# Interleaving two halves of the gated-recurrence head loop and moving three elementwise operations to GpSimd

**Trace summary.** How to read it: one execution, slowest core, us unless ns; L and a number is a source line. 1 busy time by engine, 2 the same in 40 slices (tenths; PEclk the granted TensorE clock), 3 DMA queues, 4 the chain that set the end, 5 groups by cost and what they waited for, 6 DMA issues and landing times.

```text
span 8266.2 us, 86634 instructions; the slowest of 8 cores (8231.6 to 8266.2 us)
## 1 busy us (share of the span) xinstructions
PE 6531.8 (79%) x28728; PEld 2643.5 (32%) x28728; DVE 2379.8 (29%) x3935; ACT 2233.5 (27%) x3940; POOL 755.4 (9%) x812
## 2 busy tenths in 40 slices
PE   6687687977768588888758768889876876888898
PEld 3233232323333233332323333233232333322323
DVE  2322324232332422323132332222223333212212
ACT  1222223131221323223131222422412222243152
POOL 0011010100101011010101001011010110100100
PEclk7688788988889688887878888688787887967958
DMA  6467485956759276674747758376375775734916
GB/s 104 65 94 105 62 112 72 122 74 105 97 73 128 42 102 90 82 105 70 112 67 100 97 73 109 46 98 84 49 118 75 101 100 71 106 45 63 121 19 89
DMA packets 944381, 712.64 MB, mean 86 GB/s; under 512 B 17616, under 2 KB 939344, under 8 KB 943952
## 3 DMA queue, kind: packets, MB, share of 16 engines
q0 software_dynamic: 938624, 688.02, 61.3%
q1 hardware_dynamic: 5328, 19.09, 0.7%
HBM read 1386.63 MB, written 8.39 MB: 169 GB/s over the span
## 4 chain that ended last, share of the span: by engine, by line
PE 69%; DVE 9%; ACT 8%; DMA 8%; issue 5%; DVEq 0%; ACTq 0%; SPq 0%; POOLq 0%
PE pb L346 69%; DMA s_w<-ffn_w_up 6%; ACT s_B L357 3%; ACT s_F L357 3%; DVE s_Sst L369 1%; DVE s_F L378 1%; DVE s_Sb L364 1%; ACT L357 1%; DVE s_B L360 1%; DMA out<-s_xin 1%; PE pb L349 1%; DVE s_F L649 1%; ACT s_B L373 1%; DMA s_xin<-x 1%; DVE s_B L369 1%
## 5 line engine op out<-in xcount | busy, mean ns | idle before, releaser
L346 PE MATMUL pb<-s_h,s_w 128*128 128x512 bf16 x13664 | 3436.5, 412 | 372.9 <-DVE s_h L490 170.5
L346 PEld LDWEIGHTS pb<-s_h,s_w 128*128 128x128 bf16 x13664 | 1405.1, 104 | 2356.2 <-issue 1049.0
L357 ACT ACTIVATE s_F<-pb 128x512 f32<-128x512 f32 (+1 forms) x1061 | 630.9, 595 | 3078.4 <-PE pb L346 3077.2
L346 PE MATMUL pb<-s_act,s_w 128*128 128x512 bf16 (+1 forms) x5696 | 1248.7, 381 | 93.7 <-DVE s_act L360 71.1
L360 DVE TENSOR_TENSOR s_act<-s_F,pb 128x512 bf16<-128x512 f32 x704 | 483.9, 687 | 2253.2 <-PE pb L346 2253.2
L346 PEld LDWEIGHTS pb<-s_act,s_w 128*128 128x128 bf16 x5696 | 556.7, 99 | 784.2 <-issue 153.0
L346 PE MATMUL pb<-s_B,s_cstb 128*64 128x512 bf16 (+5 forms) x1720 | 608.0, 514 | 151.5 <-ACT s_B L357 120.6
L369 DVE SCALAR_TENSOR_TENSOR s_xg<-pb,s_xg 128x512 f32<-128x512 f32 x512 | 354.0, 691 | 946.7 <-PE pb L346 946.7
L357 ACT ACTIVATE s_B<-pb,s_negD 128x512 bf16<-128x512 f32 (+3 forms) x864 | 497.4, 615 | 267.8 <-PE pb L346 233.1
L357 ACT ACTIVATE s_B<-s_xg 128x512 bf16<-128x512 f32 x416 | 241.1, 622 | 824.4 <-PE pb L346 327.1
L381 POOL DMA_DIRECT2D s_w<-ffn_w_gate x192 | 168.2, 876 | 2807.0 <-PE pb L346 2807.0
(11 more groups left out here) (90 smaller groups left out, 3120.2 us busy)
## 6 DMA issues: line engine op xcount, KB each, us to landing
s_w<-ffn_w_down POOLq DMA_DIRECT2D x256, 704.0 KB, 10.6
s_w<-ffn_w_gate POOLq DMA_DIRECT2D x128, 1024.0 KB, 14.3
s_w<-ffn_w_up POOLq DMA_DIRECT2D x128, 1024.0 KB, 16.2
s_w<-ffn_w_gate POOLq DMA_DIRECT2D x64, 768.0 KB, 7.8
s_w<-ffn_w_up POOLq DMA_DIRECT2D x64, 768.0 KB, 11.3
s_w<-wina POOLq DMA_DIRECT2D x48, 1024.0 KB, 14.0
s_w<-w_out POOLq DMA_DIRECT2D x32, 1024.0 KB, 8.6
s_w<-winb POOLq DMA_DIRECT2D x56, 512.0 KB, 5.8
```

The lines of the kernel that those rows point to most:

```text
L346: k.op("pe", lambda e: e.matmul(out, lhsT, rhs, start=start, stop=stop), R, W)
L357: k.op("act", lambda e: e.activation(out, in_, func, **kw), R, W)
```

**Timings so far.**

- profiled execution, time of the slowest core: 8268.9 us
- its span: 8266.2 us
- spans of the 8 cores: 8231.6 to 8266.2 us
- all three executions: 8268.9, 8610.23, 8765.77 us
- granted TensorE clock, mean: 0.82
- busy: PE, DVE, ACT, POOL: 79%, 29%, 27%, 9%
- instructions: PE, DVE, ACT, POOL: 28728, 3935, 3940, 812
- loads of `wina` (1024 KB), median from issue to landing over the run: 14.0 us

**Computes.**

```python
f = lb[l] + (1.0 - lb[l]) * jax.nn.sigmoid(f_raw)
q = jax.nn.silu(q_raw)
# hgrn2_recurrence(q, k = 1 - f, v = i_raw, log f), per head and per chunk;
# c_ is the running sum of log f inside the chunk
decay = exp(c_t - c_s) for s <= t
scores = einsum('bhtd,bhsd,bhtsd->bhts', q_, k_, decay)
o = scores @ v_ + (q_ * exp(c_)) @ state
state = exp(c_end)[..., None] * state + (k_ * exp(c_end - c_)).T @ v_
main = rms_norm(o, gain) * jax.nn.silu(g_raw)
```

**Change tried.** The head loop of `hgrn` is split into `S1` (projections and everything elementwise up to the decayed keys and queries) and `S2` (transposes, states, scores, output, norm). The order recorded is S1(0), S1(1), S2(0), S1(2), S2(1), ..., S1(5), S2(4), S2(5). The results that pass from S1 to S2 get two sets of buffers, by the parity of the head. Three elementwise operations of S1 (`dq`, `t1`, `qt`) go from DVE to GpSimd. To make room, a constant of ones is dropped from SBUF, so that the running sum of the forgetting gate is taken in four pieces against another constant, and the short-lived bf16 buffers (`Bt`) are two instead of four.

```diff
-        fac = sb("fac", [128, 4, 8], F32)
+        fac = sb("fac", [128, 8, 8], F32)
...
+        Xb = [sb("Xb%d" % i, [128, 512], BF16) for i in range(4)]
...
         def Bt():
-            t = Bp[6 + bc_[0] % 4]
+            t = Xb[2 + bc_[0] % 2]
...
         def hgrn(l, g):
             Wa = wrows(wina_d[l])
-            for hd in range(6):
+            th, logf, cc, dq, eq, ek, qs, t1 = Fp[0:8]
+            ktT, scT = Xb[0], Xb[1]
+
+            def S1(hd):
+                par = hd % 2
+                qt, kt, gs, vtok, kt2 = Bp[5 * par:5 * par + 5]
+                fo = 4 * par
+                freg = fac.r(par)
                 wA, wAt = loadw(Wa[:, :, hd * 512:(hd + 1) * 512], (8, 512))
                 Q, Fq, Gq, Vq = rot(), rot(), rot(), rot()
...
-                th, logf, cc, dq, eq, ek, qs, t1 = Fp[0:8]
-                qt, kt, gs, ktT, vtok, scT = Bp[0:6]
-                kt2 = Bt()
                 ACT(qs[:, :], Q[:, :], AF.Silu, [Q.r()], [qs.r()])
                 ACT(gs[:, :], Gq[:, :], AF.Silu, [Gq.r()], [gs.r()])
                 ACT(th[:, :], Fq[:, :], AF.Tanh, [Fq.r()], [th.r()], scale=0.5)
                 CP(vtok[:, :], Vq[:, :], [Vq.r()], [vtok.r()], eng="act")
                 ACT(logf[:, :], th[:, :], AF.Ln, [th.r()] + CR, [logf.r()], bias=HB(l, hd), scale=HOML(l, hd))
-                k.op("dve", lambda e, cc=cc, logf=logf: e.tensor_tensor_scan(cc[:, :], cmask, logf[:, :], 0.0, ALU.mult, ALU.add),
+                k.op("dve", lambda e: e.tensor_tensor_scan(cc[:, :], cmask, logf[:, :], 0.0, ALU.mult, ALU.add),
                      [logf.r()] + CR, [cc.r()])
-                TT(fac[:, 3, :], cc[:, 63:512:64], cc[:, 31:512:64], ALU.subtract, [cc.r()], [fac.r()])
+                TT(fac[:, fo + 3, :], cc[:, 63:512:64], cc[:, 31:512:64], ALU.subtract, [cc.r()], [freg])
                 cm_b = cc[:, 31:512:64].unsqueeze(2).to_broadcast([128, 8, 64])
                 TT(dq[:, :].rearrange("p (a b) -> p a b", b=64), cc[:, :].rearrange("p (a b) -> p a b", b=64), cm_b, ALU.subtract,
-                   [cc.r()], [dq.r()])
-                ACT(fac[:, 1, :], fac[:, 3, :], AF.Exp, [fac.r()], [fac.r()])
+                   [cc.r()], [dq.r()], eng="pool")
+                ACT(fac[:, fo + 1, :], fac[:, fo + 3, :], AF.Exp, [freg], [freg])
                 ACT(ek[:, :], dq[:, :], AF.Exp, [dq.r()], [ek.r()], scale=-1.0)
                 ACT(eq[:, :], dq[:, :], AF.Exp, [dq.r()], [eq.r()])
-                ACT(fac[:, 0, :], cc[:, 63:512:64], AF.Exp, [cc.r(), fac.r()], [fac.r()])
-                ACT(fac[:, 2, :], cc[:, 31:512:64], AF.Exp, [cc.r(), fac.r()], [fac.r()])
-                TS(t1[:, :], th[:, :], -1.0, 1.0, ALU.mult, ALU.add, [th.r()], [t1.r()])
+                ACT(fac[:, fo + 0, :], cc[:, 63:512:64], AF.Exp, [cc.r(), freg], [freg])
+                ACT(fac[:, fo + 2, :], cc[:, 31:512:64], AF.Exp, [cc.r(), freg], [freg])
+                TS(t1[:, :], th[:, :], -1.0, 1.0, ALU.mult, ALU.add, [th.r()], [t1.r()], eng="pool")
                 STT(kt[:, :], t1[:, :], HOML(l, hd), ek[:, :], ALU.mult, ALU.mult, [t1.r(), ek.r()] + CR, [kt.r()])
                 TT(kt2[:, :].rearrange("p (a b) -> p a b", b=64), kt[:, :].rearrange("p (a b) -> p a b", b=64),
-                   fac[:, 1, :].unsqueeze(2).to_broadcast([128, 8, 64]), ALU.mult, [kt.r(), fac.r()], [kt2.r()])
-                TT(qt[:, :], qs[:, :], eq[:, :], ALU.mult, [qs.r(), eq.r()], [qt.r()])
-                if not PH("h2"):
-                    continue
+                   fac[:, fo + 1, :].unsqueeze(2).to_broadcast([128, 8, 64]), ALU.mult, [kt.r(), freg], [kt2.r()])
+                TT(qt[:, :], qs[:, :], eq[:, :], ALU.mult, [qs.r(), eq.r()], [qt.r()], eng="pool")
+                return qt, kt, kt2, gs, vtok, fo, freg
+
+            def S2(hd, ctx):
+                qt, kt, kt2, gs, vtok, fo, freg = ctx
...
-                    TS(sbt[:, :], Sap, fac[:, 2, n:n + 1], None, ALU.mult, None, [sreg, fac.r()], [sbt.r()])
-                    STT(Sap, Sap, fac[:, 0, n:n + 1], KVb[n % 2][:, (n // 2) * 128:(n // 2 + 1) * 128], ALU.mult, ALU.add,
-                        [sreg, fac.r(), KVb[n % 2].r()], [sreg])
+                    TS(sbt[:, :], Sap, fac[:, fo + 2, n:n + 1], None, ALU.mult, None, [sreg, freg], [sbt.r()])
+                    STT(Sap, Sap, fac[:, fo + 0, n:n + 1], KVb[n % 2][:, (n // 2) * 128:(n // 2 + 1) * 128], ALU.mult, ALU.add,
+                        [sreg, freg, KVb[n % 2].r()], [sreg])
                     sbs.append(sbt)
...
+            pending = S1(0)
+            for hd in range(6):
+                cur = pending
+                if hd + 1 < 6:
+                    pending = S1(hd + 1)
+                S2(hd, cur)
...
-            k.op("dve", lambda e: e.tensor_tensor_scan(Dg[0:12, :], onesf[0:12, :], ee[0:12, :], carry[0:12, 0:1], ALU.mult, ALU.subtract),
-                 [ee.r(), carry.r()] + CR, [Dg.r()])
+            for q4 in range(4):
+                ini = carry[0:12, 0:1] if q4 == 0 else Dg[0:12, q4 * 128 - 1:q4 * 128]
+                k.op("dve", lambda e, q4=q4, ini=ini: e.tensor_tensor_scan(Dg[0:12, q4 * 128:(q4 + 1) * 128], onesb[0:12, :],
+                                                                           ee[0:12, q4 * 128:(q4 + 1) * 128], ini, ALU.mult, ALU.subtract),
+                     [ee.r(), carry.r(), Dg.r()] + CR, [Dg.r()])
```

More of the change, by code:

```diff
@@ L185 @@
 NV = 162
-CF_ID, CF_CNEG, CF_CMASK, CF_ONES = 0, 128, 256, 768
-NCF = 768 + 512
+CF_ID, CF_CNEG, CF_CMASK = 0, 128, 256
+NCF = 768
 CB_ID, CB_TRI, CB_BD, CB_ONES, CB_SEL = 0, 128, 256, 384, 512
@@ L201, in host_consts @@
     cf[:, CF_CMASK:CF_CMASK + 512] = cm
-    cf[:, CF_ONES:CF_ONES + 512] = 1.0
     cb = np.zeros((128, NCB), np.float32)
@@ L334, in build @@
         cmask = cstf[:, CF_CMASK:CF_CMASK + 512]
-        onesf = cstf[:, CF_ONES:CF_ONES + 512]
         identb = cstb[:, CB_ID:CB_ID + 128]
@@ L683, in hgrn @@
                    trimask.unsqueeze(1).to_broadcast([128, 4, 128]), ALU.mult, [SC.r()] + CR, [scT.r()])
-                if not PH("h3"):
-                    continue
                 O = banks[6 + (hd % 2)]
@@ L700, in hgrn @@
                     MM(O[:, n * 64:(n + 1) * 64], sbs[n][:, :], qt[:, n * 64:(n + 1) * 64], False, n == 7, [sbs[n].r(), qt.r()], [O.r()], skip=True)
-                if not PH("h4"):
-                    continue
                 sqo = Bt()
```

**Effect.** Run time went up by 1.9%.

The changed kernel is slower. Over the undisturbed executions the ratio to the kernel before is 1.0192, with a 95% interval of 1.0168 to 1.0217: 8421 to 8439 us against 8269 to 8275. On such cores the change costs 161 us (mean span of cores 0 to 3 in the profiled executions, 8417.9 against 8256.7 us).

What follows compares the result with a forecast made beforehand. Heads run one after another, no engine full; a call takes 9.1 + 16.4 + 5 x (9.1 + 7.4 + 10.4) + 12.3 = 172 us against 167, 40 us over 8 calls on 8269: 8310 us, range 8200 to 8450.

Steps and rivals of the forecast that it cites:

- the split scan and fewer buffers for squares cost a few us at most: Gate's running sum in four pieces and two short-lived buffers instead of four: together a few us at most.
- pipelining in the record is not pipelining on the engines: Head loop: ScalarE copies head 0's keys only behind head 1's exponentials, so the wait behind a projection stays, 7.4 us for 8.4.
- the load queue: First two heads of a call: head 1's weight load stands behind GpSimd's product, so 16.4 us lie between the projections.
- The way to a still slower end: Weight loads land in 14 us: four later projections wait about 4.5 us each, the first 6 more; time near 8500.
- the step per head: Five pipelined steps of a call, each 9.1 us of projections, 7.4 of waiting and 10.4 of state and output work.
- The last head's open wait: Last head's second half, 12.3 us, is exposed, with 1.9 us of waiting behind the tail before it.
- the gain without the late load: If the first load of a call were in time, the kernel would be near 8180 us.

**Why the forecast of the direction held and its size was wrong.**

The forecast was 40 us slower, 8310 us against 8269; measured were some 160, a ratio of 1.0192 (8421 to 8439 us, inside the forecast's range of 8200 to 8450 but near its upper end).

**The main cause.** Two side effects of the change, and neither is the interleaving itself. Halving the short-lived buffers from four to two makes each of the 52 norms 1.7 us longer, 87 us of waiting; put into the kernel before by itself it gave a ratio of 1.012 to 1.014. And the weight load, now behind arithmetic in GpSimd's order, leaves TensorE idle for 16.5 us in each of the 8 calls, 131 us; with the load recorded ahead of it, the kernel took 8280 us on a chip where 1.0192 of the kernel before is 8393. With both repaired the kernel took 8166.9 us beside 8396.6, and beside 8223 and 8234 before the change. The late load was in the forecast, the norms were not.

**The step that failed: "the split scan and fewer buffers for squares cost a few us at most".** The norms' part of it is 87 us of waiting. The diff's line in `Bt` got no term of its own. What was missed is that the squares' consumers are queued behind the whole down projection, so a buffer can't come free while squares become ready one by one. The number of buffers is then the number of squares that are done in advance, and each one fewer puts about 0.8 us into the open stretch. The trace before had it: in the kernel before four squares run in a burst (2.19 us) right behind the down projection. Two more squares in the burst (3.75 us), times 52 norms, are most of what the forecast lacked: its 40 us, 87 for the norms, 27 that the interleaving gave less than forecast and 12 that no wait explains make 166, where 168 were measured on the chip on which both repairs were tried. With the four buffers back in the norm alone, the norms' wait fell from 351.0 to 264.7 us and the time by 100 to 120. Of the other half of the step, the sum in four pieces, no run shows the cost by itself.

**Held: pipelining in the record is not pipelining on the engines.** It was argued that every engine still works in the order of the program, so that ScalarE copies a head's keys only behind the next head's exponentials and a wait of 7.4 us behind a projection stays. TensorE's wait after the transposes is 7.41 us.

**Held: the load queue.** The product on GpSimd was expected to end 8.3 us behind the first projection and the load 8.1 us later, 16.4 us; the trace shows 8.18 and 8.50, together 16.68. The loads for the heads behind it are in time, as forecast: TensorE waits for such a load 8 times in the whole span, once a call. The way to a still slower end, loads that land in 14 us, did not come: the profile page of the changed kernel has a median of 8.3 us for them. They are now issued over 25 us apart.

**Held: the step per head.** Five steps of 9.1 + 7.4 + 10.4 = 26.9 us were forecast. From 283.16 to 416.36 us the trace has the five in 133.2 us, 26.6 each, from 25.7 to 27.2. The last head's open wait, forecast at 1.9 us, is 1.62 us.

**Slightly off: the gain without the late load.** It was put at 89 us (8180 for 8269); with the norms and the loads repaired it is 62. The arithmetic on GpSimd can explain the difference: with the three operations back on DVE cores 0 to 3 took 8212 and 8228 us (medians of two executions) for 8256 with the load recorded ahead and the arithmetic on GpSimd. The subtraction, guessed at twice its 0.68 us on DVE, takes 1.05 us, better than the guess. But the key product that stayed on DVE takes 1.49 us beside GpSimd's product, and 0.69 when that runs on DVE as well. By the Trainium skill, "SBUF — State Buffer", section on who interferes with whom, a DVE instruction with two SBUF inputs and a GpSimd instruction that reads SBUF exclude each other; the one that starts second blocks. The trace agrees: GpSimd's product starts at 273.28 and ends at 274.66 us, the DVE product starts in between, at 273.71, and ends 0.54 us behind GpSimd's, a little less than the 0.69 us that it takes alone.

**Left open.** Both repairs together gained 230 us, 12 more than the waits that went, and the norm's alone 13 to 35 more. The waits do not simply become time. On core 4, compared with and without both repairs, with 28728 matmuls recorded in both traces, the span fell by 233 us: TensorE's busy time from 6569 to 6490 us, so 79 us, and its idle time by only 154 of the 218, for other waits grew (for the copied keys by 15 us, for the up projections' weights by 16). The same matmuls took less time while the mean granted clock rose from 0.806 to 0.820. No run changed the clock by itself, so what it is worth in the end stays open. Nor was the net effect of the split scan of the gate measured by itself, and interleaving with neither side effect and all arithmetic on DVE was not run.

**What to carry to other kernels.**

When a change shrinks a pool that others share, list every user and ask what its buffers let run ahead: where the consumer waits in an in-order queue behind something long, buffers are work done in advance, and their count is a term of the sum. When work goes onto an engine that also issues loads, look what the next load now stands behind, and record the load first. A loop is pipelined only where every engine's own order has the next stage's work behind the work that the present stage waits for.

**What the runs showed of the hardware that was not expected.**

- GpSimd took 1.05 us for a 128x512 float32 subtraction that takes DVE 0.69, 1.36 us for a product to bf16 for DVE's 0.68, and 0.61 us for the one-input operation for DVE's 0.42. So the factor is 1.4 to 2, by operation; the product ran beside DVE's in every head, so its 1.36 us may hold some waiting.
- A bf16 product of two SBUF operands on DVE took 1.49 us for 0.69 while GpSimd computed beside it: moving work off DVE made the product that stayed take twice as long.
- A weight load of 1024 KB landed in 8.3 us (median) with the change, where GpSimd issued one in some 26 us in the head loop, and in 14.0 us before it, where in the first call four were issued 5.6 to 5.9 us apart. So the longer figure in a page can be queueing and not the price of a load.
